# The GLA sum of squares: two bf16 products with ones, or one of a sum made by GpSimd

## The diff under test

The squares of the two GLA halves are written in f32 into the tiles that later hold the inverse norms (rst[1] and the first half of rst[0]). GpSimd adds them into one bf16 tile, and TensorE makes one product of that. The addition stands in GpSimd's program behind the copy of the GLA sample states; for block 15 it stands ahead of both copies, behind the issue of a weight load in the merge.

```diff
--- before.py
+++ after.py
@@ -155,7 +155,7 @@
     region4 = sb.cur
     SbA = [sb.alloc(f"SbA{x}", [128, 3, 256], BF16) for x in range(2)]
     SbL = [sb.alloc(f"SbL{x}", [128, 2, 256], BF16) for x in range(2)]
-    sqr = [sb.alloc(f"sqr{x}", [128, 2, 512], BF16) for x in range(2)]
+    sqr = [sb.alloc(f"sqr{x}", [128, 2 - x, 512], BF16) for x in range(2)]
     rst = [sb.alloc("rst0", [128, 2, 512], F32), sb.alloc("rst1", [128, 1, 512], F32)]
     region5 = sb.cur
     S0 = [sb.alloc(f"S0{x}", [128, 4, 256], F32) for x in range(2)]
@@ -250,6 +250,7 @@
     ebl_pool, qe_pool, conv_pool = sig("ebl_pool"), sig("qe_pool"), sig("conv_pool")
     on_pool, s0b_pool, fin_pool = sig("on_pool"), sig("s0b_pool"), sig("fin_pool")
     km_pool, mt_pool, y_pool = sig("km_pool"), sig("mt_pool"), sig("y_pool")
+    sum_pool = sig("sum_pool")
 
 
     ring = []
@@ -411,6 +412,8 @@
                     pool_weights(e, 3, WGV)
             if gr:
                 pool_copy(e, i - 2, 1)
+            if i > 0:
+                pool_sum(e, steps[i - 1])
             if st.b == 3:
                 e.wait_ge(fill_done.s, fill_done.at("q", i, 1))
                 if st.p < 2:
@@ -452,6 +455,7 @@
                 e.wait_ge(fill_done.s, fill_done.at("Gk", 15, 0))
                 e.wait_ge(fill_done.s, fill_done.at("Gr", 15, 1))
                 pool_fw(e, 2)
+                pool_sum(e, steps[15])
                 pool_copy(e, 14, 1)
                 pool_copy(e, 14, 0)
                 pool_kmask(e, 15)
@@ -525,6 +529,14 @@
         e.wait_ge(og_dve.s, og_dve.at(p.i, o))
         e.tensor_tensor(onT[:, p.vc(o), p.t0:p.t0 + BLK], G[o][:], rst[x][:, j if x == 0 else 0, :],
                         op=ALU.mult).then_inc(on_pool.s, on_pool.up(p.i, o))
+
+    def pool_sum(e, p):
+
+        e.wait_ge(sq_act.s, sq_act.at(p.i, 3))
+        if p.i > 0:
+            e.wait_ge(ssq_done.s, ssq_done.at(p.i - 1, 2))
+        e.tensor_tensor(sqr[1][:, 0, :], rst[1][:, 0, :], rst[0][:, 0, :], op=ALU.add).then_inc(
+            sum_pool.s, sum_pool.up(p.i))
 
     def pool_copy(e, k, x):
         e.wait_ge(s0_dve.s, s0_dve.at(k, x, 3))
@@ -778,11 +790,13 @@
 
     def pe_ssq(e, p, h):
 
-        e.wait_ge(sq_act.s, sq_act.at(p.i, 3 if h == 2 else h))
+        if h == 2:
+            e.wait_ge(sum_pool.s, sum_pool.at(p.i))
+        else:
+            e.wait_ge(sq_act.s, sq_act.at(p.i, h))
         bank = pe_bank(e, ("ssq", p.i, h), rstd_act, p.i, "ln", h)
         if h == 2:
-            e.matmul(bank[:], lhsT=ones_h[:], rhs=sqr[1][:, 0, :], start=True, stop=False)
-            mm = e.matmul(bank[:], lhsT=ones_h[:], rhs=sqr[1][:, 1, :], start=False, stop=True)
+            mm = e.matmul(bank[:], lhsT=ones_h[:], rhs=sqr[1][:, 0, :], start=True, stop=True)
         else:
             mm = e.matmul(bank[:], lhsT=ones_h[:], rhs=sqr[0][:, h, :], start=True, stop=True)
         mm.then_inc(ssq_done.s, ssq_done.up(p.i, h))
@@ -1065,9 +1079,12 @@
 
     def act_square(e, p, o):
         e.wait_ge(o_done.s, o_done.at(p.i, o))
-        if p.i > 0:
-            e.wait_ge(ssq_done.s, ssq_done.at(p.i - 1, o if o < 2 else 2))
-        e.activation(out=sqr[o // 2][:, o % 2, :], in_=PS[:, RING + o % 2, :], func=AF.Square).then_inc(
+        if p.i > 0 and o < 2:
+            e.wait_ge(ssq_done.s, ssq_done.at(p.i - 1, o))
+        elif p.i > 0:
+            e.wait_ge(on_pool.s, on_pool.at(p.i - 1, 3))
+        out = sqr[0][:, o, :] if o < 2 else rst[3 - o][:, 0, :]
+        e.activation(out=out, in_=PS[:, RING + o % 2, :], func=AF.Square).then_inc(
             sq_act.s, sq_act.up(p.i, o))
 
     def act_v(e, st, k):
@@ -1080,6 +1097,8 @@
     def act_rstd_ln(e, p, h):
         r = rst[0][:, h, :] if h < 2 else rst[1][:, 0, :]
         e.wait_ge(ssq_done.s, ssq_done.at(p.i, h))
+        if h == 0:
+            e.wait_ge(sum_pool.s, sum_pool.at(p.i))
         if p.i > 0:
             e.wait_ge(on_pool.s, on_pool.at(p.i - 1, h if h < 2 else 3))
         e.activation(out=r, in_=bank_of["ssq", p.i, h], func=AF.Ln,
```

## What the kernel has to compute

```python
def _head_rmsnorm(o, g):
    o = o * lax.rsqrt(jnp.mean(o * o, axis=-1, keepdims=True) + NORM_EPS)
    return o * g.astype(jnp.float32)
...
    o_a = _head_rmsnorm(o_a, gla_norm_g).reshape(B, T, GLA_V).astype(x.dtype) * jax.nn.silu(gr)
    p_a = jnp.einsum('btv,vd->btd', o_a, w_br_gla)
...
    o_b = _head_rmsnorm(o_b, hgrn_norm_g).reshape(B, T, HGRN_V).astype(x.dtype) * jax.nn.silu(hr)
    p_b = jnp.einsum('btv,vd->btd', o_b, w_br_hgrn)
```

## Baseline

| | |
|---|---|
| time, median of 3 runs | 833.92 us |
| time of the profiled execution | 836.47 us |
| its span on the slowest core (core 6) | 834.5 us |
| spans of the eight cores | 827.3 to 834.5 us |
| mean granted TensorE clock, core 6 and core 0 | 0.986 and 0.992 of full speed |
| busy: TensorE, VectorE, ScalarE, GpSimd | 95%, 56%, 52%, 49% |
| TensorE's share of the chain that ended last | 87% |
| TensorE's wait for the merge weights (wu<-fw), core 6 | 0.6 us |
| the same on cores 0, 2, 4 and 7 | none listed |

### Profiler output for the unedited kernel

The page is one execution under the profiler, slowest core; times in us unless marked ns, Lnnn a source line. Parts: engine busy times, 40 slices in busy tenths (PEclk is TensorE's granted clock), DMA queues, the critical chain, the costliest instruction groups (busy, mean ns, idle before and its releaser), DMA issues.

```text
span 834.5 us, 18227 instructions; the slowest of 8 cores (827.3 to 834.5 us)
## 1 busy us (share of the span) xinstructions
PE 793.5 (95%) x5646; PEld 475.7 (57%) x5716; DVE 465.9 (56%) x918; ACT 429.8 (52%) x734; POOL 411.6 (49%) x430
## 2 busy tenths in 40 slices
PE   3988999999999999999999999989999999999995
PEld 0556656657566667566667566545555555555442
DVE  2445677677587677677677677633212212222777
ACT  1546567566577566577566577442211111111886
POOL 5233675672776773775772675653222222212465
PEclk8899999999999999999999999999999999999998
DMA  9946575534545644535741335773327402111494
GB/s 123 161 82 103 77 151 114 121 96 102 120 122 109 128 96 102 119 99 108 153 95 53 83 109 102 160 151 101 60 42 127 77 11 41 52 51 51 152 304 181
DMA packets 51964, 89.49 MB, mean 107 GB/s; under 512 B 29296, under 2 KB 34432, under 8 KB 50720
## 3 DMA queue, kind: packets, MB, share of 16 engines
q1 hardware_dynamic: 41872, 58.88, 24.7%
q0 software_dynamic: 10000, 29.45, 22.7%
HBM read 85.18 MB, written 26.28 MB: 134 GB/s over the span
## 4 chain that ended last, share of the span: by engine, by line
PE 87%; DMA 5%; issue 3%; DVE 2%; ACT 1%; POOL 1%; DVEq 0%; SPq 0%; ACTq 0%; POOLq 0%
PE PS L708 31%; PE PS L881 26%; PE PS L721 11%; PE PS L946 7%; DMA wu<-wp 2%; PE PS L773 2%; PE PS L776 2%; DMA wu<-fw 2%; PE PS L734 1%; DMA S<-s 1%; PE PS L809 1%; PE PS L754 1%; PE PS L811 1%; PE PS L749 1%; PE PS L837 1%
## 5 line engine op out<-in xcount | busy, mean ns | idle before, releaser
L708 PE MATMUL PS<-xT,wu 128*128 128x512 bf16 x908 | 214.9, 381 | 4.4 <-DMA wu<-wp 1.5
L708 PEld LDWEIGHTS PS<-xT,wu 128*128 128x128 bf16 x944 | 89.0, 98 | 95.2 <-issue 6.0
L465 POOL TENSOR_TENSOR mT<-m,thb 128x413 bf16<-128x413 f32 (+1 forms) x40 | 42.3, 1057 | 163.8 <-DVE thb L1439 163.6
L881 PE MATMUL PS<-onT,wu 128*128 128x413 bf16 (+1 forms) x640 | 120.1, 341 | 0.0
L881 PE MATMUL PS<-xT,wu 128*128 128x413 bf16 (+1 forms) x640 | 118.9, 338 | 1.1 <-DMA wu<-fw 0.6
L1433 DVE SCALAR_TENSOR_TENSOR m<-tha,PS 128x413 f32<-128x413 bf16 (+1 forms) x40 | 23.4, 585 | 135.3 <-PE PS L881 130.3
L536 POOL CAST S0b<-S 128x1024 bf16<-128x1024 f32 x32 | 34.3, 1071 | 126.3 <-DVE S L1395 66.3
L721 PE MATMUL PS<-wu,xT 128*128 128x256 bf16 x768 | 90.5, 274 | 3.1 <-ACT g L999 2.5
L1163 ACT ACTIVATE tha<-PS 128x413 bf16<-128x413 f32 (+1 forms) x40 | 20.7, 517 | 137.2 <-PE PS L881 137.1
L881 PEld LDWEIGHTS PS<-xT,wu 128*128 128x128 bf16 x640 | 62.3, 98 | 50.5 <-issue 1.4
L881 PEld LDWEIGHTS PS<-onT,wu 128*128 128x128 bf16 x640 | 62.7, 98 | 49.6 <-issue 1.4
(11 more groups left out here) (159 smaller groups left out, 1263.2 us busy)
## 6 DMA issues: line engine op xcount, KB each, us to landing
S<-s SPq DMA_DIRECT2D x32, 512.0 KB, 5.5
s<-S SPq DMA_DIRECT2D x32, 512.0 KB, 3.9
wu<-wp POOLq DMA_DIRECT2D x20, 512.0 KB, 8.0
wu<-fw POOLq DMA_DIRECT2D x8, 1024.0 KB, 10.1
xtp<-xtok SPq DMA_DIRECT2D x16, 512.0 KB, 4.7
y<-xn SPq DMA_DIRECT2D x16, 512.0 KB, 3.8
onT<-wp POOLq DMA_DIRECT2D x7, 512.0 KB, 12.6
xT<-xb POOLq DMA_DIRECT2D x3, 1024.0 KB, 10.3
```

What stands on the lines that cost most here:

```text
L465: e.tensor_tensor(mT[:, dc, t0:t0 + n], m1[k % 2][:, 0:n], thb[k % 2][:, 0:n], op=ALU.add).then_inc(mt_pool.s, mt_pool.up(k))
L708: mm = e.matmul(bank[:], lhsT=wslot(st.p, piece)[:, col:col + 128], rhs=xT[:, c, X0 + st.t0:X0 + st.t0 + BLK], start=(c == 0), stop=(c == 7))
L881: mm = e.matmul(bank[:, 0:n], lhsT=wu[:, 2 * (dc % 3) + q // 2, w0:w0 + 128], rhs=rhs, start=(c == 0), stop=(c == 7))
```

## Expected

TensorE, busy 95% of the span, was taken as the bound. Core 6: 14 x 0.22 = 3.1 less 1.9 gives 1.2 us, 832.7 us; cores without the load wait 830.6 us. Leaning to the first: 832.1 us, range 830.3 to 833.8.

## Timing with the edit

Slower: a run takes 1.0% more time than it did.

The changed kernel takes 842.92 us (median of 4 runs, 840.62 to 844.01) against 833.96 us before: ratio 1.0104, 95% interval 1.0081 to 1.0126. It is slower by 9.0 us. In the profiled executions the cores' spans are 833.6 to 841.4 us, where they were 827.3 to 834.5 us; their mean rose from 830.1 to 837.1 us.

What follows compares the result with a forecast made beforehand.

Steps and rivals of the forecast that it cites:

- One of TensorE's two products less is worth 0.22 us per group of squares: TensorE, 16 groups of squares: each 512-column product removed saves 0.22 us, their spacing in the stream, not its 0.38 us duration.
- The forecast bound: TensorE, whole kernel: the products taken away save 16 x 0.22 = 3.5 us at most.
- The addition costs 1.24 us on GpSimd, the squares in f32 cost nothing: GpSimd's added 512-column f32 addition takes 1.24 us, priced like its products of that shape; ScalarE's squares keep 0.6 us.
- The addition is hidden in an ordinary step: Ordinary steps: the last square ends 3.6 us before TensorE asks for the sum, so the 1.24 us addition costs nothing.
- The first load of merge weights, in step 15, goes out 1.9 us later, and core 6 pays that in full: Step 15: load issued behind the addition, 1.9 us later; core 6, already waiting 0.58 us for it, loses all 1.9 us.
- The way to a slower kernel: Late 1 MB load and addition beside VectorE's state updates lengthen the merge's start by 3 us more, 835.8 us; slower 0.09.

## Review

### Why the prediction was wrong

The prediction said 832.1 us, within 830.3 to 833.8; measured were 842.92 us against 833.96 us before. The main cause is contention between GpSimd and VectorE that the added instruction brought about by its place. In GpSimd's program the addition stands ahead of the mask of the sample keys (two instructions, 2.89 us) and pushes it by 2.2 us, and the mask then lies beside VectorE's first scan of the step (a running sum of the log decays over 512 tokens). In step 11 (of steps 0 to 15, one of those with a weight load) that scan grew from 1.21 to 3.55 us, and over the kernel the 48 scans grew from 62.3 to 76.2 us on core 5. With the mask cut from 2.89 to 0.97 us and all else of the change kept, the kernel took 831.24 us; with the addition moved behind the mask, 832.86 us. With TensorE's second product put back and the addition kept it took 841.55 us, so the product taken away is not the cause.

The profiled executions show where the time went: the mean span of the eight cores rose by 7.0 us, from 830.1 to 837.1 us, and 5.5 of these lie in the loop over the steps (480.8 to 486.3 us from the first product with the decay weights to that of step 15). With the short mask that stretch took 477.1 us, with the addition behind the mask 479.8 us.

Point by point:

- **One of TensorE's two products less is worth 0.22 us per group of squares.** Right. Step 12, which ends in no wait, is shorter by just that (29.52 against 29.74 us). With the second product left out of the kernel before and nothing added, the kernel took 831.71 us, 2.0 us less; the mean span of the eight cores fell by 2.9 us. The forecast bound was 3.5 us, which the interval of that run (down to 0.9957) just holds.
- **The addition costs 1.24 us on GpSimd, the squares in f32 cost nothing.** Right, 1.27 us and an unchanged 0.59 us.
- **The addition is hidden in an ordinary step.** This step failed. It looked only at whether the sum is there in time for TensorE, and it is: TensorE never waits for it in the changed kernel. It did not ask what stands behind the addition in GpSimd's program and what VectorE does at the new time of that work. In step 11 the scan ends 2.3 us late, and the keys and the copy of the first read-out of the sample states (so) come 2.0 us late with it. TensorE, which needs the PSUM bank that this copy frees, stops 0.75 us at the end of the step. On core 5 such waits went from 1.8 us in 3 places to 7.3 us in 6. They stand at the end of two kinds of steps: those with a weight load between addition and mask, where the mask is latest (3, 7 and 11, without a wait before), and those with the samples' own norm (6, 10 and 14, which waited before too).
- **The first load of merge weights, in step 15, goes out 1.9 us later, and core 6 pays that in full.** The delay is right: on core 5 the issue stands 1.93 us behind TensorE's product with the decay weights, where it stood 0.19 us ahead of it. The price was 1.4 us and not 1.9 us: core 6 waits 1.93 us for the weights in place of 0.58 us. On core 5, the slowest core after the change, there is no wait for this load, and with the short mask the kernel took 831.24 us with a wait of 1.9 us for it on its slowest core. So the load does not decide.
- **The way to a slower kernel was seen in the wrong pair.** The prediction named the late load and the addition beside VectorE's state updates, 835.8 us. Addition and updates do overlap, by 0.7 us in step 11 (394.79 + 1.27 and 395.35), and both keep their lengths, 1.27 us and 2.15 us. The update reads one tile from SBUF and one from PSUM; the scan reads two from SBUF, the log decays (g) and a mask (msk).

The timelines show how the two engines share: not by halves, but in turns. In step 11 the scan starts while the mask is at work, and mask (2.89 us) and GpSimd's copy of the sample states behind it (1.03 us) keep the lengths they have alone, while the scan ends 1.08 us after the copy. In steps 8 and 12 it is the other way round behind the mask: counted from TensorE's product with the decay weights of the step, the mask ends at 4.82 us, the scan gets its turn and ends at 5.91, and the copy, started at 4.83, takes 1.90 us in place of 1.04. The Trainium skill, SBUF — State Buffer, section "SBUF: two separate sides", says that the port pair shared by GpSimd and VectorE is "an exclusive lock, not a bandwidth split", and that an operation of VectorE with two SBUF inputs contends for it with an instruction of GpSimd that reads SBUF. These traces agree: the scan took 3.55 us beside the mask and the copy, and 1.22 us with the short mask out of its way.

That the slowest core lost 9 us is more than these waits alone: they grew by 5.5 us in the loop, and 14 products of 0.22 us are gone from it. On core 3, the fastest, the loop from the first product with the decay weights to that of step 15 takes 483.12 us (479.43 us before), on core 5 489.63 us (480.46 us before). Of the 6.5 us between the two cores, 3.0 lie in steps 1 and 2, where core 5 was as slow before the change (39.79 us in step 1 then and 39.57 us now, 32.91 and 32.81 us in step 2). Two more things stand between them. In step 6 all eight cores wait 2.15 to 2.30 us for so; core 0, where the wait ends at 240.92, keeps the full clock behind it, but on core 5, where it ends at 245.10, the granted clock falls. The busy times by stretches, core 5 and then core 0 (columns: stretch, length, busy us and instructions of TensorE, weight loads, VectorE, ScalarE and GpSimd, granted clock, DMA share, GB/s):

```profile
240.00:245.00 5.00, 2.81 (x19) 1.44 (x17) 4.95 (x6) 4.53 (x8) 4.31 (x4) 1.00 0.01 2
245.00:247.50 2.50, 2.40 (x10) 1.01 (x11) 0.69 (x1) 2.15 (x7) 2.50 (x4) 0.74 0.49 101
247.50:250.00 2.50, 2.50 (x16) 1.07 (x15) 0.76 (x2) 0.00 (x0) 2.50 (x3) 0.58 0.11 21
```

```profile
240.00:245.00 5.00, 4.08 (x32) 2.22 (x33) 2.22 (x6) 3.10 (x10) 5.00 (x6) 1.00 0.27 53
245.00:247.50 2.50, 2.45 (x21) 1.44 (x20) 2.04 (x6) 2.19 (x3) 1.88 (x2) 1.00 0.73 166
```

A granted clock of 0.58 means mostly the lower of TensorE's two levels, 1.2 GHz in place of 2.4. Two groups of 8 products take 2.52 and 2.83 us there in place of 1.89, which is 1.6 us, and step 6 takes 34.02 us on core 5 and 32.43 us on core 3. On cores 4 and 6 the first group behind this wait is longer too, 2.57 and 2.79 us. The other thing is the wait for the transposed keys, 3.9 us on core 5 against 1.1 us before. Whether the late scans make these waits longer stays open: with the short mask and its scans in time, core 5 still had 2.5 us of them. Core 5 also began late: its first product with the decay weights stands at 31.05 us, 3.07 us later than before, behind longer waits for the first weights and tokens (15.0 against 11.8 us), and no run here ties that to the change.

### What to carry to other kernels

An instruction added to an engine with idle time is not free because its result comes early enough. Go down that engine's program to the next place where it idles, shift all work up to there by what was added, and look at what the neighbour engine runs at the new times. Where VectorE reads two operands from SBUF, an instruction of GpSimd beside it can hold it for the whole length of the latter, so the place of a GpSimd instruction can matter more than its length: with the same addition behind the mask, the kernel took 832.86 us in place of 842.92 us.

### What the runs showed of the hardware

- The scan is held for the rest of GpSimd's mask and for the copy behind it: 3.55 us for one that takes 1.21 us alone, though the mask works on 16 of the 128 partitions only.
- When GpSimd's mask ends, either the waiting scan or GpSimd's next copy may get the turn: with TensorE's second product put back beside the addition, which makes the copy ready 0.22 us later, the scan of step 6 took 2.27 us in place of 3.27 us.
- GpSimd's addition beside VectorE's update from PSUM and one SBUF operand lengthened neither (1.27 and 2.15 us).
- Behind the same wait of 2.29 us of TensorE in step 6 the granted clock fell on core 5 (0.74 and 0.58 in the next two stretches of 2.5 us) and stayed at 1.00 on core 0.
